# Norms by a power on GpSimd, and a final norm in smaller pieces, in an eight-core transformer layer

### Which function is being tuned?

```python
xn = rmsnorm(h, norm_mix_g)                       # x * rsqrt(mean(x*x) + 1e-6) * g
y_a = multiscale_pool(u, w_group, scale) @ w_a_proj
a = softmax_1 - lam * softmax_2                   # 8 heads, two maps each
y_b = (rmsnorm(a @ v, subln_g) * 0.8) @ w_b_proj  # norm of each head: "subln"
h = h + (g_a * y_a + g_b * y_b) @ w_out           # residual 1: norm "h1"
h = h + cross_attention(rmsnorm(h, norm_cross_g), rmsnorm(mem, norm_mem_g)) # residual 2: norm "h2"
h = h + square(relu(rmsnorm(h, norm_mlp_g) @ w_ff1)) @ w_ff2                # residual 3: norm "h3"
out = rmsnorm(h, final_norm_g)
```

### What was edited?

Four of the norms (`subln`, `h1`, `h2`, `h3`) get their factor by one GpSimd instruction, variance to the power -0.5, in place of a ScalarE root and a VectorE reciprocal. The square of the residuals is scaled by D^-0.5, so that the variance is a sum with epsilon added. In the last norm the second half of the residual is added and squared in two quarters; GpSimd multiplies the first half by the gain ahead of time, ScalarE scales it and stores it from its own queue, VectorE makes the second half, which is stored from the queue of before.

```diff
+            def power(name, c0, n):            # GpSimd
+                pool.wait_ge(var_ready, NORM[name])
+                nc.gpsimd.tensor_tensor(RS[:, c0:c0 + n], VAR[:, c0:c0 + n], POWER.broadcast_to([P, n]), ALU.pow).then_inc(rstd_ready, 1)
+            pool.wait_ge(power_set, 1)
+            power("subln", C_SUB, HEADS)
+            power("h1", C_H1, 1)
+            power("h2", C_H2, 1)
+            pool.wait_ge(*in_sbuf("down", 0))
+            pool.wait_ge(final_gain_loaded, 16)
+            nc.gpsimd.tensor_tensor(NAT[0][:, 0:HALF], H[:, 0:HALF], FG[:, 0:HALF], ALU.mult).then_inc(gained, 1)
+            power("h3", C_H3, 1)
...
             high_for("u", 1, 1, ahead=0)       # ScalarE
-            root("subln", C_SUB, HEADS)
             ck_high(1)
             high_for("u", 1, 1)
             act.wait_ge(head_factors, 1)
...
-            root("h1", C_H1, 1)
             high_for("cq", 0, 1)
             act.wait_ge(rstd_ready, NORM["h1"])
...
-            root("h2", C_H2, 1)
...
-            for i in range(2):
-                h_square("h3", ("down",), C_H3, i)
-            root("h3", C_H3, 1)
+            h_square("h3", ("down",), C_H3, 0)
+            high_for("down", 1, 15)
+            for i in range(1, 3):
+                act.wait_ge(h3_added, i)
+                c = slice(HALF + (i - 1) * CDH, HALF + i * CDH)
+                square(("h3", i), H[:, c], SQ[:, 0:CDH], SS[:, C_H3 + i:C_H3 + i + 1], scale=D ** -0.5)
+            act.wait_ge(gained, 1)
+            act.wait_ge(rstd_ready, NORM["h3"])
+            A(NAT[1][:, 0:HALF], NAT[0][:, 0:HALF], ACT.Copy, scale=RS[:, C_H3:C_H3 + 1]).then_inc(gained, 1)
+            act.wait_ge(gained, 2)
+            act.dma_start(out[:, 0:HALF], NAT[1][:, 0:HALF]).then_inc(out_stored, 16)
...
-            rstd("subln", ("head", h), C_SUB, HEADS, P)       # VectorE
+            variance("subln", ("head", h), C_SUB, HEADS, P)
+            dve.wait_ge(rstd_ready, NORM["subln"])
             V.tensor_tensor(SCL[:], RS[:, C_SUB:C_SUB + HEADS], RL[:, :, 0], ALU.mult).then_inc(head_factors, 1)
...
+            def variance_of_h(name, c0, last=1):
+                dve.wait_ge(squared, SQUARED[name, 0])
+                follows(V.tensor_scalar(SS[:, c0:c0 + 1], SS[:, c0:c0 + 1], EPS, None, ALU.add))
+                if last == 2:
+                    dve.wait_ge(squared, SQUARED[name, 1])
+                    follows(V.tensor_tensor(SS[:, c0:c0 + 1], SS[:, c0:c0 + 1], SS[:, c0 + 1:c0 + 2], ALU.add))
+                dve.wait_ge(squared, SQUARED[name, last])
+                V.tensor_tensor(VAR[:, c0:c0 + 1], SS[:, c0:c0 + 1], SS[:, c0 + last:c0 + last + 1],
+                                ALU.add).then_inc(var_ready, 1)
...
-            rstd("h1", ("h1", 1), C_H1, 1, D, halves=True)    # and h2 likewise
+            variance_of_h("h1", C_H1)
...
-            rstd("h3", ("h3", 1), C_H3, 1, D, halves=True)
+            finished("down", 1, 15)
             dve.wait_ge(final_gain_loaded, 16)
             for i in range(2):
-                c = slice(i * HALF, (i + 1) * HALF)
-                V.scalar_tensor_tensor(out=NAT[1][:, c], in0=H[:, c], scalar=RS[:, C_H3:C_H3 + 1], in1=FG[:, c],
-                                       op0=ALU.mult, op1=ALU.mult).then_inc(out_ready, 1)
+                c = slice(HALF + i * CDH, HALF + (i + 1) * CDH)
+                V.tensor_tensor(H[:, c], bank_of("down", 1)[:, i * CDH:(i + 1) * CDH], H[:, c],
+                                ALU.add).then_inc(h3_added, 1)
+            variance_of_h("h3", C_H3, last=2)
+            dve.wait_ge(h3_added, 2)
+            dve.wait_ge(rstd_ready, NORM["h3"])
+            V.scalar_tensor_tensor(out=NAT[1][:, HALF:], in0=H[:, HALF:], scalar=RS[:, C_H3:C_H3 + 1], in1=FG[:, HALF:],
+                                   op0=ALU.mult, op1=ALU.mult).then_inc(out_ready, 1)
```

More of the change, by code:

```diff
@@ L62 @@
 LAMBDAS = ("lambda_q1", "lambda_k1", "lambda_q2", "lambda_k2")
-C_X, C_OWN, C_MEM, C_H1, C_H2, C_H3, C_SUB = 0, 8, 10, 12, 14, 16, 18
+C_X, C_OWN, C_MEM, C_H1, C_H2, C_H3, C_SUB = 0, 8, 10, 12, 14, 16, 19
 NSTAT = C_SUB + HEADS
@@ L536, in build @@
         LAM = keep("lambda_parts", [P, 8])
+        POWER = LAM[:, 6:7]
         NM = keep("neg_max", [P, 2, 2])
@@ L613, in build @@
         root_ready = sem("root_ready")
+        power_set = sem("power_set")
+        gained = sem("gained")
         rstd_ready = sem("rstd_ready")
@@ L636, in build @@
         out_ready = sem("out_ready")
+        h3_added = sem("h3_added")
         edge = sem("edge")
@@ L643, in build @@
         SQUARES += [("head", h) for h in range(MEM_AT, HEADS)]
-        SQUARES += [(n, i) for n in ("h1", "h2", "h3") for i in range(2)]
+        SQUARES += [(n, i) for n in ("h1", "h2", "h3") for i in range(3 if n == "h3" else 2)]
         SQUARED = {n: i + 1 for i, n in enumerate(SQUARES)}
@@ L763, in _ @@
             load_units(FIRST["out", 0], len(UNITS))
-            for i in range(2):
-                sp.wait_ge(out_ready, i + 1)
-                c = slice(i * HALF, (i + 1) * HALF)
-                sp.dma_start(out[:, c], NAT[1][:, c]).then_inc(out_stored, 16)
+            sp.wait_ge(out_ready, 1)
+            sp.dma_start(out[:, HALF:], NAT[1][:, HALF:]).then_inc(out_stored, 16)
             sp.wait_ge(out_stored, 32)
@@ L1474, in h_square @@
                 act.wait_ge(*in_sbuf(*source, i))
-                square((name, i), H[:, i * HALF:(i + 1) * HALF], SQ[:], SS[:, column + i:column + i + 1])
+                square((name, i), H[:, i * HALF:(i + 1) * HALF], SQ[:], SS[:, column + i:column + i + 1],
+                       scale=D ** -0.5)
             for i in range(2):
@@ L1582, in signal_free, with variance @@
                 ins.then_inc(bank_free[BANK[what][0]], 1)
-            def variance(name, last, c0, n, count, halves=False):
+            def variance(name, last, c0, n, count):
                 dve.wait_ge(squared, SQUARED[last])
-                if halves:
-                    follows(V.tensor_tensor(SS[:, c0:c0 + 1], SS[:, c0:c0 + 1], SS[:, c0 + 1:c0 + 2], ALU.add))
                 c = slice(c0, c0 + n)
@@ L1595, in reciprocal @@
                 dve.wait_ge(rstd_ready, NORM[name])
-            def rstd(name, last, c0, n, count, halves=False):
-                variance(name, last, c0, n, count, halves)
-                reciprocal(name, c0, n)
+            def variance_of_h(name, c0, last=1):
[7 more added lines that the diff above has]
+                                ALU.add).then_inc(var_ready, 1)
             def columns_low(hi, lo, *what, scale=None):
@@ L1612, in _ @@
             V.memset(ONES[:], 1.0).then_inc(stats_set, 1)
+            V.memset(POWER, -0.5).then_inc(power_set, 1)
             V.memset(FROW[:], 0.0).then_inc(stats_set, 1)
@@ L1951, in _ @@
             split_for("up", 1, 1)
-            rstd("h2", ("h2", 1), C_H2, 1, D, halves=True)
+            variance_of_h("h2", C_H2)
             def ff_low(i):
@@ L1967, in _ @@
                     split_for("down", i, j)
-                add_to_h("down", i, 15)
-            rstd("h3", ("h3", 1), C_H3, 1, D, halves=True)
+                if i == 0:
+                    add_to_h("down", 0, 15)
+            finished("down", 1, 15)
             dve.wait_ge(final_gain_loaded, 16)
             for i in range(2):
-                c = slice(i * HALF, (i + 1) * HALF)
-                V.scalar_tensor_tensor(out=NAT[1][:, c], in0=H[:, c], scalar=RS[:, C_H3:C_H3 + 1], in1=FG[:, c],
-                                       op0=ALU.mult, op1=ALU.mult).then_inc(out_ready, 1)
+                c = slice(HALF + i * CDH, HALF + (i + 1) * CDH)
[6 more added lines that the diff above has]
+                                   op0=ALU.mult, op1=ALU.mult).then_inc(out_ready, 1)
 SHARED = ("mem", "w_in", "w_pool_group", "w_a_proj", "w_b_proj", "w_gate", "b_gate", "w_out", "w_cq", "w_ckv", "w_co",
```

### Where does the old version spend its time?

How to read it: one execution, slowest core, us unless ns; L and a number is a source line. 1 busy time by engine, 2 the same in 40 slices (tenths; PEclk the granted TensorE clock), 3 DMA queues, 4 the chain that set the end, 5 groups by cost and what they waited for, 6 DMA issues and landing times.

```text
span 531.5 us, 7263 instructions; the slowest of 8 cores (526.8 to 531.5 us)
## 1 busy us (share of the span) xinstructions
PE 491.7 (93%) x2810; PEld 425.4 (80%) x2810; DVE 370.0 (70%) x463; ACT 290.2 (55%) x435; POOL 75.7 (14%) x59
## 2 busy tenths in 40 slices
PE   0799999999999999999978979999999898999995
PEld 0688868899888998899867978788888676888873
DVE  0879996672577425750586849979884688997885
ACT  1872443421432124731334789837875659998672
POOL 0203423260233414030140000000000000000000
PEclk9999999999999999999997979999999999999998
DMA  7995608531449117430299799999974699999971
GB/s 191 336 194 154 154 1 264 124 128 41 72 131 258 55 41 198 81 118 1 47 247 292 230 322 296 327 303 297 328 242 157 195 345 300 315 292 336 316 269 43
DMA packets 65348, 106.88 MB, mean 201 GB/s; under 512 B 3321, under 2 KB 25210, under 8 KB 65058
## 3 DMA queue, kind: packets, MB, share of 16 engines
q1 hardware_dynamic: 64018, 104.24, 66.1%
q10 hardware_dynamic: 1296, 2.18, 1.2%
HBM read 103.75 MB, written 2.66 MB: 200 GB/s over the span
## 4 chain that ended last, share of the span: by engine, by line
PE 64%; DVE 18%; ACT 7%; DMA 5%; issue 3%; SPq 2%; POOL 0%; DVEq 0%; ACTq 0%
PE bank L836 18%; PE bank L838 18%; PE bank L837 18%; DVE w_lo L1569 9%; PE transpose_banks L861 3%; DMA w_raw<-in_w_ff 3%; ACT w_hi L1218 2%; DMA w_raw<-in_w_in 2%; SPq L704 1%; PE bank L922 1%; PE transpose_banks L873 1%; PE score_banks L906 1%; PE score_banks L907 1%; DVE pooled_lo L679 1%; DVE x_t_squared L1628 1%
## 5 line engine op out<-in xcount | busy, mean ns | idle before, releaser
L1569 DVE TENSOR_TENSOR w_lo<-w_raw,w_hi 128x1024 fp32r<-128x1024 f32 x170 | 209.3, 1269 | 27.6 <-POOL w_hi L780 13.2
L1218 ACT ACTIVATE w_hi<-w_raw 128x1024 fp32r<-128x1024 f32 x128 | 128.4, 1052 | 17.9 <-DMA w_raw<-in_w_ff 9.5
L836 PE MATMUL bank<-w_hi,x_t_hi 128*128 128x256 f32 (+1 forms) x288 | 86.9, 302 | 0.7 <-DVE w_lo L1569 0.7
L837 PE MATMUL bank<-w_lo,x_t_hi 128*128 128x256 f32 (+1 forms) x288 | 84.9, 295 | 0.0
L838 PE MATMUL bank<-w_hi,x_t_lo 128*128 128x256 f32 (+1 forms) x288 | 84.9, 295 | 0.0
L836 PE MATMUL bank<-x_t_hi,w_hi 128*128 128x512 f32 x128 | 51.8, 405 | 16.6 <-DVE x_t_lo L1620 15.4
L780 POOL TENSOR_SCALAR w_hi<-w_raw 128x1024 fp32r<-128x1024 f32 x38 | 46.8, 1241 | 128.4 <-PE bank L838 94.4
L836 PEld LDWEIGHTS bank<-w_hi,x_t_hi 128*128 128x128 f32 x288 | 55.1, 191 | 3.5 <-DVE w_lo L1569 1.3
L837 PEld LDWEIGHTS bank<-w_lo,x_t_hi 128*128 128x128 f32 x288 | 55.1, 191 | 1.5 <-issue 0.5
L838 PEld LDWEIGHTS bank<-w_hi,x_t_lo 128*128 128x128 f32 x288 | 55.1, 191 | 1.3
L1700 DVE CUSTOM_DVE_ANT_0 scores<-score_banks,bias_tile 128x1024 f32<-128x1024 f32 x16 | 19.6, 1224 | 52.4 <-PE score_banks L907 51.9
(11 more groups left out here) (206 smaller groups left out, 939.8 us busy)
## 6 DMA issues: line engine op xcount, KB each, us to landing
w_raw<-in_w_ff SPq DMA_DIRECT2D x64, 512.0 KB, 13.4
w_raw<-in_w_in SPq DMA_DIRECT2D x32, 512.0 KB, 10.7
w_raw<-in_w_gate SPq DMA_DIRECT2D x16, 512.0 KB, 11.1
w_raw<-in_w_ckv SPq DMA_DIRECT2D x16, 512.0 KB, 14.7
x_t<-in_x_keys_t SPq DMA_DIRECT2D x8, 512.0 KB, 12.0
bias_tile<-row_scratch SPq DMA_DIRECT2D x8, 512.0 KB, 6.3
w_raw<-in_w_b_proj SPq DMA_DIRECT2D x8, 512.0 KB, 11.2
w_raw<-in_w_a_proj SPq DMA_DIRECT2D x8, 512.0 KB, 6.3
```

What stands on the lines that cost most here:

```text
L836: mm(acc, ah, bh, start=start, stop=False)
L837: mm(acc, ah, bl, start=False, stop=False)
L1218: A(WH[slot][:], WR[RAW[high][0]][:], ACT.Copy).then_inc(w_hi_act, 1)
L1569: V.tensor_tensor(WL[slot][:], WR[RAW[split][0]][:], WH[slot][:].bitcast(F32), ALU.subtract).then_inc(w_lo, 1)
```

### How fast was the old version?

| | before |
|---|---|
| median of two runs | 538.48 us (534.47 and 542.5) |
| profiled execution | 533.34 us, span of its slowest core 531.5 us |
| spans of the eight cores | 526.8 to 531.5 us |
| TensorE busy | 491.7 us, 93% |
| VectorE busy | 370.0 us, 70% |
| ScalarE busy | 290.2 us, 55% |
| GpSimd busy | 75.7 us, 14% |

### What was expected?

TensorE, busy 93% of the span, was taken as the bound, so norms cost only where it idles. Savings of 2.5, 0.5 and 1.2 us make 4.2, less 0.5 gives 3.7 us; from about 534.5 to 531.0 us, range 526.5 to 537.5.

### Faster or slower?

The edit hardly moved the run time (-0.33%).

| | before | after |
|---|---|---|
| median | 533.96 us (31 runs) | 532.42 us (33 runs) |
| ratio to before | | 0.9967, 95% interval 0.9958 to 0.9977 |
| profiled execution, span of its slowest core | 531.5 us | 529.1 us |
| spans of the eight cores | 526.8 to 531.5 us | 522.0 to 529.1 us |

0.33% of 533.96 us is 1.8 us, with 1.2 to 2.2 us as the interval: faster, by less than 2%. The medians are over all runs; the ratio leaves out those in which the cores of one die ran at a lower clock and the time was some per cent longer.

The account below looks back on a forecast made before the run.

Parts of the forecast that it names:

- The heads: Norm of the heads: load and root leave ScalarE, splits start near 301 instead of 305.1 us, saving 2.5 us.
- The first residual norm: First residual norm: TensorE has no idle time there, so nothing is saved.
- The second residual norm: Second residual norm: TensorE idles 1.07 us before transposes, but a lead is mostly waited for again; 0.5 us saved.
- The end: Last norm to the stores: everything is on the path; 1.2 us saved in sum.
- quarters: At the end: the addition of 0.69 us and its square become two overlapped quarters, saving about 0.3 us.
- a saved instruction: At the end: variance, root and reciprocal become addition and power; one small VectorE instruction saved, 0.2 us.
- the second product beside the first: At the end: second of two products, 1.42 us together, moves to ScalarE, stores on two queues; 0.7 us saved.
- The power: At the end: GpSimd's power, with no price in any row, put at 0.4 us, root and reciprocal together.
- The slower hand-over through GpSimd: Over the whole kernel: passing through GpSimd costs some 0.5 us, taken off the 4.2 us of savings.
- The way to the other side: Heads, second norm and end: a power of several microseconds delays VectorE's splits some 3 us each, giving 541 us.

### Why the kernel became 0.33% faster, and where the prediction was right and wrong

The kernel takes 533.96 us before and 532.42 us after (ratio 0.9967, 0.9958 to 0.9977). The main cause is the norm of the attention heads. There ScalarE had to load a table (1.28 us), then stood 2.40 us waiting for the variance, and only behind the root came four weight splits of 3.89 us and the scaling of the heads, for which TensorE stood idle 3.75 us. With the root taken away, two splits run in the time of that wait, and from the variance to the first transpose of the heads are 4.57 us instead of 5.96 on every core. With that one norm changed alone the kernel took 0.9946 of the time of before (0.9922 to 0.9971). On the same chip the whole change with one small GpSimd multiply added took 0.9997 (0.9968 to 1.0026), although its stretch at the heads was short as well. So the cause is shown in that stretch and by the kernel with it alone; the 1.8 us of the whole kernel were measured on one chip and not found again on this one, whose clock was lower, and why is not shown.

It is the order, not GpSimd and not the load. With the norms on ScalarE and VectorE as before, and the root, load and all, only moved behind two more splits, the same stretch was 4.57 us on four cores, 4.88 to 4.93 us on three and 6.07 us on one. That kernel's time, ratio 0.9982 (0.9945 to 1.0020), agrees but does not show it by itself. The Trainium skill, "ScalarE: Activation LUTs", section "What ACT_TABLE_LOAD costs", gives about 1283 ns for the load, and the traces agree: 1.28 us. It adds a drain of about 1.38 us to each; in these traces none is to be seen, as with the root moved the load began 0.01 us behind the end of a split and the root 0.02 us behind the load, and the measurement decides.

Point by point:

- The heads. The forecast let the four splits start near 301 us instead of 305.1 us, for 2.5 us. Right in mechanism, too large. The wait shrank by 1.4 us; the stage from the variance to residual 1 by 1.95 us on average, as TensorE's clock behind the shorter idle stayed at 2.4 GHz on four cores where it had fallen to 1.2 GHz on all eight. I had let all four splits start early; the last two wait for TensorE to free slots (1.50 and 0.37 us), and that limit is in the profile only once the root is gone.
- The first residual norm, forecast nothing: right. TensorE did not idle there in either kernel.
- The second residual norm. The forecast gave 0.5 us, because late loads would take back the rest of TensorE's idle time there, which was 1.75 us (0.68 and 1.07). The idle was gone and the stretch from residual 1 to the last residual addition shrank by 0.62 us on average, but that the number is near is luck. On the one core that kept its clock this stretch shrank by 2.2 us (159.43 to 157.21); on the seven others TensorE's clock fell for 3.4 us near 412 us, ahead of the norm, and cost 1.56 us. What the forecast had in mind came on three of these cores: with waits for late splits of 0.2 to 0.6 us each they took 0.9 to 1.9 us longer than the other four. Two cores of the kernel before were late in that stretch in the same way, by 0.8 and 1.4 us. With both residual norms changed alone the ratio was 1.0003 (0.9983 to 1.0023), a table load of 0.87 us net at the end included.
- The end. The forecast took 0.3 us off for quarters, 0.2 us for a saved instruction and 0.7 us for the second product beside the first, 1.2 us in all: this step failed. It became 0.22 us longer, 6.78 us instead of 6.56 from the last residual addition, and 0.27 us longer with the new end alone. The term that missed most is the 0.7 us for moving the second product beside the first. It was hidden already: the first half's store is issued when the first product is done, its data starts to move 0.8 us later, and the second product ends 0.2 us before that. From the start of the products to the end of the span were 4.2 to 4.4 us before and after. With both products again in turn on VectorE and both stores on one queue, all else as changed, the end was 6.71 to 6.89 us, the same. The 0.5 us for quarters and a saved instruction missed too: from the addition to the variance are 1.67 us before and after, as two squares each pay their own read of the accumulator (0.19 us). The power was put at 0.4 us, as much as root and reciprocal, and took 0.54 us; with its hand-overs it is 0.88 us from the variance to the products, where root and reciprocal took 0.63. That 0.25 us is what the end lost.
- The slower hand-over through GpSimd, forecast to cost 0.5 us in all. At the heads it is 1.33 us, the factors coming 2.02 us behind the variance in place of 0.69, and it costs TensorE nothing, since ScalarE's last split ends later still. In the kernel with the root moved behind two splits the factors were ready 0.87 us sooner than by the power, and the transposes came no sooner.
- The way to the other side was a power of several microseconds that holds VectorE back, some 3 us at each of three norms, for 541 us (9 us on 531.0 or 534.5 us would be 540.0 or 543.5 us). The power took 1.67 us at the heads, 1.46 us at the first two residual norms and 0.54 us at the end, and at those two residual norms VectorE goes on with its splits meanwhile.
- The total, forecast 3.7 us less (534.5 less 3.7 is 530.8 us, where the forecast has 531.0): measured 1.8 us (1.2 to 2.2), half of it. The 1.2 us of the end that did not come are most of what is missing. The range of 526.5 to 537.5 us holds the 532.42 us, but it holds the 533.96 us of no change as well, so that it says little for the steps.

### What carries over to other kernels?

On an engine that works through its list in order, look at what stands behind a wait, not at what the waiting instruction costs: moving a root behind two more weight splits shortened the wait of TensorE at the heads as much as a whole other engine did. A last product is not on the path when it ends before the store of the piece before it has begun to move data: take the end from the first store's issue and the bytes behind it. And when the gain is a third of a per cent, compare stretches between fixed instructions on all cores; the part of the kernel that no edit touched differed by 1.3 us between two profiles.

### What the hardware did that I had not expected

GpSimd's power depends on columns and on VectorE. One column took 0.54 us when VectorE waited, eight took 1.67 us when VectorE waited too, so an estimate is (1.67 - 0.54) / 7 = 0.16 us a column. One column took 1.46 us at the first two residual norms, where VectorE was subtracting weight splits from two SBUF operands.

The same shows larger in GpSimd's product of 128x512. It took 1.29 us on one core of the changed kernel, 2.21 us on most and 3.34 us on another, each time beside splits. With the new end alone it took 2.1 us on some cores and up to 14.6 us on others; here core 4 (timeline):

```profile
517.10 14.81 DVE L1614 TENSOR_TENSOR w_lo<-w_raw,w_hi 128x1024 fp32r<-128x1024 f32 x12
...
517.32 12.37 POOL L846 TENSOR_TENSOR natural<-residual,final_gain 128x512 f32<-128x512 f32 x1 [239.27 <-DVE residual L1965]
```

Twelve splits without a pause, one every 1.23 us, and GpSimd's product as long as ten of them. It goes the other way too: in the changed kernel one of the splits beside the product took 2.32 us instead of 1.22 (shortest, median, longest in ns in the first line below), and TensorE then waited 0.58 us for a split:

```profile
L1590 DVE TENSOR_TENSOR w_lo<-w_raw,w_hi x5: 1212/1218/2319, 501.8 to 508.0; 128x1024 fp32r<-128x1024 f32 x5
...
507.02 0.50 PE L851 MATMUL bank<-w_hi,ff_t_hi 128*128 128x512 f32 x1 [0.58 <-DVE w_lo L1590]
```

With the product taken out of the change no core had such a wait in that stage; but the kernel before, which has no such product, had one on two of its cores (0.31 and 0.50 us), so the wait is not the product's alone. The Trainium skill, "SBUF — State Buffer", section "Who interferes with whom", says that a VectorE instruction with two SBUF inputs contends with a GpSimd instruction that reads SBUF, by an exclusive lock. By that rule the splits and the product should hold each other up, and the traces agree. The power at those two norms started 0.16 us behind the start of a split and ended 0.40 us behind that split's end, so its extra 0.92 us fit a wait for the rest of the split. That this wait is the cause was not tried by an experiment of its own.

The clock's fall near 412 us came without any edit near it and behind an idle time of 1.88 us that the kernel before has too. The traces show that it happened on seven cores of eight and what it cost, 1.56 us. It does not hang on the edits alone: in the kernel with the new end alone, which up to there does what the kernel before does, it fell in that place on two of eight cores, and with the heads' norm alone changed on none. Why it came on seven cores in this profile and on none before stays open.
